# Scaling by X in halves of two units instead of four, with a wait of TensorE on each half

## The chip, the cores and the metric

The kernel runs on the 8 cores of one Trainium2 chip. Each core computes one of the eight batch entries, with the same program and without talking to the others. The metric is the device time in microseconds of the slowest core. All rows shown are of that core (core 4) in one profiled execution.

## The reference

The block is one layer. Per batch entry: 4096 positions of width 1024, in float32.

```python
h = rmsnorm(x, norm_g); proj = h @ w_in                      # 5632 columns
q, k, v, z_a, u_b, v_b, z_b, g_a, g_b = split(proj)
y_a = stick_breaking_attention(q, k, v) * silu(z_a)          # 8 heads of 64
y_b = spatial_gating(gelu(u_b), gelu(v_b), ...) * silu(z_b)  # 128-position chunks
x = x + (sigmoid(g_a)*(y_a @ w_up_a) + sigmoid(g_b)*(y_b @ w_up_b)) @ w_out
return rmsnorm(x, final_norm_g)
```

The attention of a query `t` over keys `s < t` is `z = q.k/8`, `log_keep = log_sigmoid(-z)`, `log_stick` the sum of `log_keep` over the keys between `s` and `t`, and `w = exp(log_sigmoid(z) + log_stick)`, then `w @ v`.

## The kernel before, in words

**The work.** Two bodies of work share the engines. The first is the fills: part A (norm, transposes, and the projections to q, k, v and z_a, for all 8 tiles of 512 positions) and then part B (the gating branch, the merge gates, the up projections and the output projection, tile by tile). Each fill is a product of TensorE into one of three PSUM banks (`ps5` to `ps7`), emptied by ScalarE or VectorE. The second is the attention, in 32 chains (8 query tiles of 512, by 4 pairs of heads). It runs beside the fills.

**The attention.** A chain is cut into superblocks of G times 128 keys, G being 4, 8, 12 or 16, and a superblock into G units. For a unit, `pe_z` multiplies keys by queries into a PSUM pair (L810, on the diagonal also L816), and ScalarE's `act_sig` writes the sigmoid as one slot of a ring of 28 slots, 1024 float16 columns each (L1040). VectorE's `dve_pr` makes running products over the units of the superblock (L1390, 500 in all). ScalarE takes the logarithm of the last product (L1050), `pe_c` sums logarithms over the keys (L826), and `act_x` exponentiates that into a buffer X (L1056), one of four. There are 576 units in 76 superblocks.

**The step that is changed.** `dve_x` (L1398) multiplies ring slots by X. One instruction takes four neighbouring slots, 4096 columns, X being read four times. There are 144 of these, one for each group of four units. `pe_o` (L844) then multiplies the four slots of a group by differences of v, eight matmuls in all, summed in the bank OB over the whole chain. It waits once, ahead of its first matmul, for the group's scaling (`v_x`), and tells at its end that the four slots are free (`t_o`); `act_sig` waits for `t_o` before it writes a slot again. When a chain is done, `dve_y` (L1413) reads OB, and the next chain's first `pe_o` waits for it (`v_y`).

**What sets the order.** Each engine runs its instructions in order. Which stream is next is written out in four tables, `PE_ORDER`, `ACT_ORDER`, `DVE_ORDER` and `SP_ORDER`, as letters with counts, and `follow` takes the next item of the stream named. For TensorE `f` is half a fill (four matmuls in most), `a` a step of the attention (one unit's `pe_z`, or a `pe_c`), and `o` one `pe_o`. For ScalarE `e`, `r` and `a` are emptied banks, the rest of the fills' work, and the attention. For VectorE `p`, `x` and `y` are running products, scalings and chain ends, `e` and `r` the fills' work. For SP, whose queue issues the loads and most stores, `f` is what the fills need, `q`, `z` and `d` are the attention's loads of q, z_a and the differences of v, and `y` its stores. The steps of `PE_ORDER`'s attention stream are in a fixed sequence of 652 (576 units and 76 superblocks), called ticks here. `BY_VECTOR` lists banks that VectorE empties in ScalarE's place.

Of the kernel before, what the change touches and what calls it, by code (L numbers as in the profile page):

```python
# [32 lines left out]


PE_ORDER = unpacked(
    "43f2a2f3a3fa22f2a5f2a10f2a2f2a4f2a10f2a4f2a4f2a4f2a8fafa4faoa2f2a2fo2f2a2fo2a3fo2a3f2a2f2a4f2a4f2a5f"
    "3ao2aoa2o10f2a2f2a4fafa3f2a2f2a3f2a7f2a3fa2fa2f2o2afo2a3fo2f2a5f2a3f2a2f2a7f2a2f2a5f3o2a3f2a3f2a3f2a"
    "4fafa6f2a4f2afo4f2aof2a3fo2a2f2a3f2a7f2a2f2a4f2o2a3f2a3fo2a3f2a3f2a3f2a5f2a2f2a4f2o2a3fo2a3f2a3f2a2f"
    "2a2f2a3f2a6f2a3f2afo2f2ao2fo2a3fo2a3f2a2f2a2f2a5f2a9f2a2f2a4f2o2ao2ao8a3f2a3fafa2f2a4f2o2a3f2o2a3f2a"
    "3f2a2f2a2f2a6f2a2f2afo2fo2a3f2o2a3f2a2f2a4f2a3f2a5fo2a3f2o2a2f2a6f2a6f2a2fao3f2a3fo4a3f2a3f4a2o2afo"  # L40
    "2a2f2a3f2a3fa2f2a5f2o2a3f2a3f2a3f2a6f2a2f2ao3fo2a3fo2a2f2a2f2a3f3a2f2o2a3f2a3f2a3f2a7f2a2f2aoafa4f2o"
    "2a2f2a6f2a7f2a2faof2a3fo2a3f2af4a4f2af2a4fo2a3f2o2a3f2a2f2a2f2a4f3a3f2o2a3fo2a3f2a3f2a3f2a4f4ao2fo2a"
    "fo2a3f2a4f2a2f2a5fa2f2afaofa3f2o2a3f2a4f2a7f2a2f2a2f2a2of2a3fo2a2f2a2f3a3fa3faf2a5f2o2aof2a3f2a3f2a"
    "3f2a6f2af2ao2f2a3f2o2a3f2a2f2a2f2a4faf2a3fo2a4f2o2a3f2a4f2a2f4a2f2a3f2a4f2o2a3fo3a4fa4f3a3fafa2fa4f"
    "3ao2f2afo2a2fo2ao3afa2f2a4f4aofo2a3fo2a3f2a3f2a3f2a2f2a3f3af2o2a3f2o2a3f2a3f2a3f2a2f2a4f2a3f2a5fo2a"
    "3f2o2a2f2a6f2a3f2a6f2a5f2a2fao3fo2afo2aoafa2f2af4a5f2a2f2a5f2o2a3fo2a3f2a3f2a2f2a2f2a3f2a5fa2f2a3f2o"
    "2a3f2o2a3f2a2f3afa2f2a3f2a6f2a2f2a2foaoa3fo2a3fo2a3f2a6f2a4f2a3f2a2f2a2fao3fo2afo2ao7afa3f2a3f2a2f2a"
    "4f2o2a3f2o2a3f2a3f2a2f2a2f2a3f2a5faf2a3f2o2a3fo2afo2a3f2a2f2a3f2a3f2a6fafa2f2a2o2a2f2a3f2o2a4f2a3f2a"
    "5f2a3f2a4fa2f2ao2f2a2fo2aoao8afa5fa2fa2f2aoao2a3fa2o3f2a6fa6f4o32f")
ACT_ORDER = unpacked(  # L50
    "2re2re2r3er2er6erer3ae2aea4er3ere2a2e2aere2are2ae2a3e2aere2aere2a2eae3aer5araeae5ae2are2ae2a2er2a2e"
    "9ara3e2ae2aer2ae6aereae3a2e6aer2ae2re3aerae2ae2ar6aeaere3a2e3ar2a2rea2e4aer2aeaer9aereae3ae2ar2e2ae"
    "2a2e4ae4ae4ae6a2e4ae2ae2ae2ae4ae4aeaea2e2ar2ear2e3a3r2are2ra2eae3rear2e3a2e2are3reae19aeae3a2e4a2e4a"
    "e6aere4a2e8ar3ar2ar3a2era2era3era2e2r2aea2e2ra2eae2r2ar2a2er2arare5a3er6ae2ae5aeae2ae2ae2ae6aere2ae"
    "2ae4ae4ae6ar3ar3ar2a2e3a2r2eaere2a2e2ra2e2rea2e2rerae2aeaer2a2r2a3earae2ae10ae2ar2ae2ae6a2e2ae2ae3ar"
    "ae2ae6ae7ar3ar3ar2a2ear2a3e2re2a2e2r2a4ra2ereraer4ae2a2e2r2ae2a3er3arae7aeae4a2e4aear5a2e4a2e4ae2ae"
    "7arar3ar3a2e6ar2e2ara2rae2a3ra3e2ra2eae3r2aer2e2area2eaer3aer12ae6ae4a2e4aear3ae4ae4a2e4a2e8ar3ar2ar"
    "3a2era2era2r2ae3ra2e2rea2e3re3aea2e2rae4a3ear2ae3ar8aeae2ae2ae2ae2ae4arar3a2e2ae2ae8ar6ar2ara2e2ara"
    "2e2ae2r2e2a2e2ra2e2rea2e3r4ar2er3aea2erer2ae2ae16aeae3aer4a2e4ae2ae4a2e2ar4ar6ar2ar5ara2e4ar2ae2ra2e"
    "ra2r2e2a3e2ra2eae3r2area2e2aea2e2r2ar2are19a3e2aea2e2ae2a5e4r")  # L60
DVE_ORDER = unpacked(
    "6re3re4rer3e2re2r7e2r2e2re2pepep3e2r2erer2p2ep2e6r2e2pe2repe2p2epe2rpeprerp2epep3erx2eryx2erxyexrepy"
    "pepy3p2r3pe2rp2e2p3xyrx2eryp5epepr2er2pepepe2prpex2e2xey2rxerepyrper2per2prepe2per2erp2exe2xr2py2pe"
    "2pe2re2p2rerepep2erx2erx3exrperepy3pe4p2rp2exrx2erexpe2pe2pype2p2epepe2p2exex2ex4py2pepepepe2pepepep"
    "3exexe2xpr3pryr3pe3r2pe3r2pe7rpe9rperp6r2e2r2xr2x3rpy2rp2rp2rprp4e3rprpe2pepr2pxpx2e2xpr2py2p2epr3pe"
    "per2pep2er2x2e2xr2py2p2eperpeprpepererexexexr2p2r2p2erprp3rp7rprxe3rxe3rprprpy3rp4rerprp3rp3rp3rp3r"
    "2xexrp2rp2rpr3p2er2erp2rp2exrx2eprpy4p2er2p3eprxexexr3pepepr3p2er2x2eprpy2pepepe2re2pererprx2r2e2xp"
    "3r2p4rp3r2p4re3rpe9rp4rx2erx2rpre2ryp2rp2rp2rp2r2pr2p4e3rprpx2e2xr2epepr5pepeprpe2xexpr3peypeperpepe"
    "pr2p2er3x2epr3pepeprepre2pe2rep2rx2e2xrp3ryp4rpre2rep8rper2prp3rp4rprp3r2xerx2rp3re2rp2re2rp2rprp4e"
    "3r2prpe2per3x2epry5p2epr2pep2eprxexexr5p2epr3p2er2epre2xexeper2pyrerpeprprpr2pr3p2eprxe2re2x4rp3rpre"  # L70
    "p4re2rprprp3rp4rpe2rp3rp4rerp3rerp4rxrx2e2xepe2ry2rpepepr5pepeprpxp2x5p2epr2p3epr3p2er4x4pyp2eprpep"
    "2erpeprpe2pererexexexr2p2r2p2e2r3pe3rpe4rp3rpre6rerp8rp4rxer3x2rp3rey2rp2rp2rpe2rpr2p4e3rprpepexrpx"
    "2expr5pepepr3pepeprepep2eprxexe2xprepypep2e2r2pe4peprepre2peperx2rx2e2x2rprp2r2p4rp3rpre6reper2prp3r"
    "p4rerp4rp2rp2rxer3x2rp2ry2rp2rpr2pepr3e2rpr2pepeprpxpx2e2xper3p2epr5peper3pepepre2x2e2xpr3epyrp2epr"
    "2pe2pe2per2perpreprepxrx2r2e2xe2p3r2prp3rp3rprep3rpe3rprp4rp4rpe2rp7rx2erxe2x2rpy2rp2rp2rpr2pepr3e2r"
    "2pr2pxp3x11p4xy2er3er2er2er2er2er2erer3e2r2ere3r2e2r")
SP_ORDER = unpacked(
    "29fq4d3fq5fq6fq3f4d4fq4fy6fyfzfyz2f4dqy2zq3fyf2d2fzyfz6fq4fy2fz3f2dyq2fz10f2dyqz13fqf2dfy2fz3fqf2dyf"
    "z10f2dyqz10f2dqyfz5f2dqyfz2f2dyfqz3fdy3fzfq2f2d2fdy4fzqf2d2fdyz3fq2d4fdyz3fq2d6fdyfz2f2dq2fdyfz4f2dq"
    "3fdyfz5f2dq3fdyz3f2dq4fdyz4f2dq6fdyfzf2dfq2fdyfz6f2dq6fdyfz2f2dfq3fdy3fz4f2d5fdy3f2d5fdy5f2d8fdy9f")  # L80
# [1496 lines left out]
```

## Time and profile before

| what | before |
|---|---|
| runs (us) | 1541.71, 1624.25, 1636.65; median 1624.25 |
| profiled execution: time, span of the slowest core (us) | 1547.02, 1542.6 |
| spans of the other cores in it (us) | 1512.8 to 1538.9 |
| busy, PE / DVE / ACT | 1347.5 / 1196.8 / 1141.2 us |
| busy share of the span, PE / DVE / ACT | 87% / 78% / 74% |

The span runs from the core's first to its last instruction; the execution's own time has a further 4.4 us around it. PE is TensorE's matmuls, PEld its weight loads, DVE VectorE, ACT ScalarE, SPq the queue of SyncE. A busy share is an average over stages, and matmuls are pipelined, so that busy times of matmuls in a timeline overlap a little.

### The profile page before, as it was taken

What the parts mean: (1) busy time and instruction counts of PE and PEld (TensorE: products, weight loads), DVE (VectorE), ACT (ScalarE), POOL (GpSimd) and SP (SyncE); (2) the same over time, 40 slices, a digit from 0 to 9 for tenths busy, and PEclk for the clock granted to TensorE, in tenths of its full rate; (3) what the DMA queues carried; (4) which work ended last, traced back from release to release, by engine and by line L of the source; (5) the groups of instructions that cost most, each with busy time, mean ns of one, the idle gap of its engine ahead of it and who ended that gap; (6) DMA issues with size and microseconds to landing.
All of it is one profiled execution on the core that took longest, in us unless ns stands there. A gap on an engine that the chain in (4) does not pass through costs nothing.

```text
span 1542.6 us, 26810 instructions; the slowest of 8 cores (1512.8 to 1542.6 us)
## 1 busy us (share of the span) xinstructions
PE 1347.5 (87%) x7409; PEld 566.1 (37%) x7543; DVE 1196.8 (78%) x1677; ACT 1141.2 (74%) x1420; POOL 144.7 (9%) x153
## 2 busy tenths in 40 slices
...
GB/s 221 159 164 176 170 142 122 152 188 127 111 187 85 170 187 124 104 165 179 131 112 199 147 102 155 175 118 99 152 177 135 114 197 141 109 162 157 151 143 96
DMA packets 95103, 227.79 MB, mean 148 GB/s; under 512 B 24816, under 2 KB 56048, under 8 KB 87792
## 3 DMA queue, kind: packets, MB, share of 16 engines
...
## 4 chain that ended last, share of the span: by engine, by line
PE 55%; issue 11%; ACT 11%; DVE 10%; DMA 10%; SPq 1%; POOL 1%; DVEq 0%; ACTq 0%; POOLq 0%
PE ps L744 11%; PE lp L810 7%; PE ps L844 7%; PE ps L697 6%; PE ps L767 5%; PE ps L777 5%; ACT ring L1040 4%; DMA U<-x 4%; DVE ring L1398 4%; PE ps L737 3%; PE lp L826 3%; PE ps L731 3%; PE ps L700 2%; DMA U<-w 2%; ACT L L1050 2%
## 5 line engine op out<-in xcount | busy, mean ns | idle before, releaser
L1040 ACT ACTIVATE ring<-lp 128x1024 f16<-128x1024 f32 x576 | 565.2, 1028 | 183.5 <-PE lp L810 135.4
L1390 DVE TENSOR_TENSOR ring<-ring 128x1024 f16<-128x1024 f16 x500 | 342.3, 687 | 100.4 <-ACT ring L1040 88.6
L1398 DVE TENSOR_TENSOR ring<-ring,X 128x4096 f16<-128x4096 f16 x144 | 325.4, 2285 | 49.5 <-ACT X L1056 49.4
L810 PE MATMUL lp<-q,kT 64*128 64x512 bf16 x1152 | 214.6, 416 | 52.1 <-ACT ring L1040 41.0
L744 PE MATMUL ps<-U 128*128 128x512 bf16 x993 | 244.5, 387 | 14.1 <-DVE U L1130 4.4
L697 PE MATMUL ps<-U 128*128 128x512 bf16 x739 | 179.6, 390 | 13.0 <-DVE U L1236 3.7
L844 PE MATMUL ps<-ring,dvb 128*64 128x512 f16 x1152 | 153.2, 398 | 27.9 <-DVE ring L1398 27.2
L744 PEld LDWEIGHTS ps<-U 128*128 128x128 bf16 x1024 | 94.6, 99 | 147.4 <-issue 51.9
L767 PE MATMUL ps<-U 128*128 128x512 bf16 x486 | 124.2, 393 | 17.6 <-DVE U L1313 6.2
L810 PEld LDWEIGHTS lp<-q,kT 64*128 64x128 bf16 x1152 | 68.3, 138 | 188.9 <-issue 186.4
L777 PE MATMUL ps<-U 128*128 128x512 bf16 x498 | 117.7, 383 | 5.0 <-DMA U<-w_s 3.5
L737 PE MATMUL ps<-U 128*128 128x512 bf16 x496 | 114.8, 379 | 2.3 <-issue 1.0
L697 PEld LDWEIGHTS ps<-U 128*128 128x128 bf16 x768 | 72.4, 100 | 107.9 <-issue 35.6
L1474 POOL TENSOR_TENSOR st<-st,nh 128x1 f32<-128x1 f32 x32 | 24.2, 755 | 814.4 <-DVE st L1371 814.2
L844 PEld LDWEIGHTS ps<-ring,dvb 128*64 128x64 f16 x1152 | 59.9, 112 | 109.1 <-issue 77.1
L1056 ACT ACTIVATE X<-lp 128x1024 f16<-128x1024 f32 x76 | 75.7, 1018 | 26.7 <-PE lp L826 26.7
L1283 DVE TENSOR_TENSOR U<-ps,U 128x512 f16<-128x512 f32 x116 | 77.4, 685 | 19.4 <-PE ps L767 18.4
L826 PE MATMUL lp<-L,cstb 128*128 128x512 f16 x272 | 75.9, 402 | 18.2 <-ACT L L1050 17.9
L1050 ACT ACTIVATE L<-ring,tiny 128x1024 f16<-128x1024 f16 x76 | 84.5, 1143 | 2.5 <-DVE ring L1390 2.0
L767 PEld LDWEIGHTS ps<-U 128*128 128x128 bf16 x512 | 47.7, 100 | 82.7 <-issue 35.6
L777 PEld LDWEIGHTS ps<-U 128*128 128x128 bf16 x512 | 47.8, 98 | 69.5 <-issue 17.5
L737 PEld LDWEIGHTS ps<-U 128*128 128x128 bf16 x512 | 47.5, 98 | 63.1 <-issue 10.2
...
## 6 DMA issues: line engine op xcount, KB each, us to landing
...
```

What stands on the lines that cost most here:

```text
L697: ins = e.matmul(ps, lhsT=W1[:, c, col:col + 128], rhs=hT1[t % 2][:, c, :], start=(c == 0), stop=(c == 7))
L737: ins = e.matmul(ps, lhsT=w[:, c, m * 128:(m + 1) * 128], rhs=hT3[:, c, :], start=(c == 0), stop=(c == 7))
L744: ins = e.matmul(ps, lhsT=w[:, o + c * 128:o + (c + 1) * 128], rhs=hT3[:, c, :], start=(c == 0), stop=(c == 7))
L767: ins = e.matmul(ps, lhsT=w[:, o + c * 128:o + (c + 1) * 128], rhs=(ya3 if kind == "pa" else gs3)[:, c, :], start=(c == 0), stop=(c == 3))
L777: ins = e.matmul(ps, lhsT=mT3[:, c, b * 128:(b + 1) * 128], rhs=w[:, c, :], start=(c == 0), stop=(c == 7))
L810: ins = e.matmul(ps[:, hh * 512:(hh + 1) * 512], lhsT=kT[HP[hh], p, base + i:base + 128 * G:G], rhs=qb[ch % 4][HP[hh], :], start=True, sto ...
L826: ins = e.matmul(ps[:, hh * 512:(hh + 1) * 512], lhsT=nLater if j == s else nOnes, rhs=Lb[j % 3][:, hh * 512:(hh + 1) * 512], start=(j == ...
L844: ins = e.matmul(OB[HP[hh], :], lhsT=dvb[b % 2][:, r0 + i, hh * 64:(hh + 1) * 64], rhs=ring[:, slot(k), hh * 512:(hh + 1) * 512], start=fi ...
L1040: e.activation(out=ring[:, slot(k), :], in_=ZP[TICK["z", k] % 2], func=AF.Sigmoid, scale=-0.125).then_inc(a_sig, 1)
L1050: e.activation(out=Lb[s % 3], in_=ring[:, slot(kl), :], func=AF.Ln, bias=tiny).then_inc(a_ln, 1)
L1390: e.tensor_tensor(out=ring[:, slot(k), :], in0=ring[:, slot(k - 1), :], in1=ring[:, slot(k), :], op=ALU.mult).then_inc(v_pr, 1)
L1398: e.tensor_tensor(out=ring[:, k:k + 4, :], in0=ring[:, k:k + 4, :], in1=Xb[s % 4].unsqueeze(1).to_broadcast([128, 4, 1024]), op=ALU.mult). ...
```

## The change

`dve_x` scales two slots per instruction instead of four, so there are 288 of 2048 columns instead of 144 of 4096. `pe_o` stays one step of eight matmuls, but waits for the first half ahead of its first matmul and for the second half ahead of its fifth. `act_x` counts in halves when it waits for a buffer X to be free. All four order tables are new. They hold the same number of each letter, except that `x` stands 288 times in `DVE_ORDER`. `BY_VECTOR` is as it was.

```diff
     def pe_o(e, g):
-        e.wait_ge(v_x, g + 1)
         for k in range(4 * g, 4 * g + 4):
+            if k % 2 == 0:
+                e.wait_ge(v_x, k // 2 + 1)
             s, i = UNITS[k]
@@ act_x
         if s >= 4:
-            e.wait_ge(v_x, (SBS[s - 4][3] + SBS[s - 4][2]) // 4)
+            e.wait_ge(v_x, (SBS[s - 4][3] + SBS[s - 4][2]) // 2)
@@ dve_x
-        s = UNITS[4 * g][0]
-        k = slot(4 * g)
+        s = UNITS[2 * g][0]
+        k = slot(2 * g)
         e.wait_ge(a_x, s + 1)
         e.wait_ge(v_pr, PR[SBS[s][3] + SBS[s][2]])
-        e.tensor_tensor(out=ring[:, k:k + 4, :], in0=ring[:, k:k + 4, :],
-                        in1=Xb[s % 4].unsqueeze(1).to_broadcast([128, 4, 1024]), op=ALU.mult).then_inc(v_x, 1)
+        e.tensor_tensor(out=ring[:, k:k + 2, :], in0=ring[:, k:k + 2, :],
+                        in1=Xb[s % 4].unsqueeze(1).to_broadcast([128, 2, 1024]), op=ALU.mult).then_inc(v_x, 1)
@@ dve_scalings
-        for g in range(NGRP):
+        for g in range(2 * NGRP):
             dve_x(e, g)
@@ the ends of PE_ORDER, DVE_ORDER and the start of SP_ORDER
-    ... a3fa2o3f2a6fa6f4o32f
+    ... a6fa2fo4f3o32f
-    ... 2pr2pxp3x11p4xy2er3er2er2er2er2er2erer3e2r2ere3r2e2r
+    ... 2rprx4e2rx2r6x8p8xy2er3er2er2er2er2er2erer3e2r2ere3r2e2r
-    29fq4d3fq5fq6fq3f4d4fq4fy6fyfzfyz2f4dqy ...
+    29f4d2q8fq3fq6f4d3fq5fy4fyz3fzyf4dy2fzq ...
```

## Rows read from the trace of the kernel before

**Rows 1.** The page's busy table: engine, busy us, share, instructions.

```profile
PE 1347.5 (87%) x7409; PEld 566.1 (37%) x7543; DVE 1196.8 (78%) x1677; ACT 1141.2 (74%) x1420; POOL 144.7 (9%) x153
```

**Rows 2.** Busy time from 400 to 1500 us; then clock, DMA share, GB/s.

```profile
400.00:1500.00 1100.00, 984.79 (x5330) 403.36 (x5422) 934.00 (x1319) 878.32 (x1086) 89.72 (x72) 0.96 0.42 144
```

**Rows 3.** The chain that ended last: shares of the span by engine and line.

```profile
PE 55%; issue 11%; ACT 11%; DVE 10%; DMA 10%; SPq 1%; POOL 1%; DVEq 0%; ACTq 0%; POOLq 0%
PE ps L744 11%; PE lp L810 7%; PE ps L844 7%; PE ps L697 6%; PE ps L767 5%; PE ps L777 5%; ACT ring L1040 4%; DMA U<-x 4%; DVE ring L1398 4%; PE ps L737 3%; PE lp L826 3%; PE ps L731 3%; PE ps L700 2%; DMA U<-w 2%; ACT L L1050 2%
```

**Rows 4.** Waits, whole span: engine, line, releaser, us in total, times, longest.

```profile
ACT ring L1040 <- PE lp L810: 135.4, 109, 4.4
DVE ring L1390 <- ACT ring L1040: 88.6, 91, 9.9
DVE ring L1398 <- ACT X L1056: 49.4, 30, 5.1
PE lp L810 <- ACT ring L1040: 41.0, 49, 7.8
PE ps L844 <- DVE ring L1398: 27.2, 25, 2.1
PE ps L767 <- DVE U L1313: 6.2, 4, 2.7
PE ps L744 <- DVE U L1130: 4.4, 5, 1.9
PE ps L777 <- DMA U<-w_s: 3.5, 3, 2.1
PE ps L744 <- DVE ring L1398: 1.8, 1, 1.8
```

**Rows 5.** Groups by line: busy us and mean ns, idle before and its releasers.

```profile
L1398 DVE TENSOR_TENSOR ring<-ring,X 128x4096 f16<-128x4096 f16 x144 | 325.4, 2285 | 49.5 <-ACT X L1056 49.4
L1390 DVE TENSOR_TENSOR ring<-ring 128x1024 f16<-128x1024 f16 x500 | 342.3, 687 | 100.4 <-ACT ring L1040 88.6 <-DVE ring L1390 1.2
L844 PEld LDWEIGHTS ps<-ring,dvb 128*64 128x64 f16 x1152 | 59.9, 112 | 109.1 <-issue 77.1
```

**Rows 6.** Timeline at the last chain: start, us, instruction, idle before it.

```profile
1489.73 8.90 DVE L1398 TENSOR_TENSOR ring<-ring,X 128x4096 f16<-128x4096 f16 x4 [5.07 <-ACT X L1056]
...
1495.26 2.78 PE L844 MATMUL ps<-ring,dvb 128*64 128x512 f16 x24
...
1498.77 1.05 PE L844 MATMUL ps<-ring,dvb 128*64 128x512 f16 x8 [0.73 <-DVE ring L1398]
1500.14 0.75 DVE L1413 SCALAR_TENSOR_TENSOR U<-ps,vls,za 128x512 bf16<-128x512 f32 x1 [1.51 <-PE ps L844]
```

**Rows 7.** Timeline of VectorE, two neighbouring instructions.

```profile
1448.01 0.68 DVE L1390 TENSOR_TENSOR ring<-ring 128x1024 f16<-128x1024 f16 x1
1448.61 0.75 DVE L1413 SCALAR_TENSOR_TENSOR za<-ps,vls,za 128x512 bf16<-128x512 f32 x1
```

**Rows 8.** Timeline of one group whose output products wait, VectorE and TensorE.

```profile
1436.13 2.29 DVE L1398 TENSOR_TENSOR ring<-ring,X 128x4096 f16<-128x4096 f16 x1
...
1438.67 1.05 PE L844 MATMUL ps<-ring,dvb 128*64 128x512 f16 x8 [1.52 <-DVE ring L1398]
```

**Rows 9.** Timeline of TensorE: output products between other work, none waiting.

```profile
1442.07 1.90 PE L744 MATMUL ps<-U 128*128 128x512 bf16 x8
1443.90 1.05 PE L844 MATMUL ps<-ring,dvb 128*64 128x512 f16 x8
1444.89 0.65 PE L810 MATMUL lp<-q,kT 64*128 64x512 bf16 x4
1445.47 1.05 PE L844 MATMUL ps<-ring,dvb 128*64 128x512 f16 x8
```

**Rows 10.** ScalarE's table loads by the line ahead of which they stand.

```profile
L1050 ACT ACT_TABLE_LOAD x43 | 55.2, 1283 | 3.7 <-DVE ring L1390 3.0
L1040 ACT ACT_TABLE_LOAD x17 | 21.8, 1283 | 11.3 <-PE lp L810 11.1
```

**Rows 11.** Waits of SP's queue, whole span.

```profile
SPq L603 <- PE ps L767: 323.1, 56, 12.4
SPq L635 <- PE ps L844: 234.8, 39, 17.2
```

More of the change, by code:

```diff
@@ L35 @@
 PE_ORDER = unpacked(
[L36 to L49, printed above, removed]
-ACT_ORDER = unpacked(
[L51 to L60, printed above, removed]
@@ L61 @@
-DVE_ORDER = unpacked(
[L62 to L76, printed above, removed]
@@ new lines @@
+    "43f2a2f4a4f2a24f2a12f2a2f4a14f2a4f2a4f2a4f2a8f2a3fa2foa2fo2a4fof2a2fo2a3f2a4f2a2f2a3f2a4f2a4f3aoao2a"
+    "o4fo6f2a2f2a4f2a4f2a2f2a3f2a7f2a3fa2fa2f2o2afo2a6fo2a3f2a4f2a2f2a7f2a2f2a5f3o2a3f2a3f2a3f2a4fafa6f2a"
+    "4f2a3f2o2a4fo2a3f2a3f2a4f2a4f2a2f2a4fo2a3f2o2a3f2a3f2a3f2a3f2a5f2a2f2a4f2o2a3fo2a3f2a3f2a2f2a2f2a3f"
+    "2a6f2a3f2a3foaoa2fo2a3fo2a3f2a2f2a2f2a5f2a9f2a2f2a4f2o2ao2ao6a3f2a2f2a4f2a2f2a3f2o2a3f2o2a3f2a3f2a2f"
+    "2a2f2a6f2a2f2ao3fo2a3f2o2a3f2a2f2a4fafa2f2a5f2o2a3fo2af2a2f2a8fa2f2ao2fo2a4f2a2fafa3f2a6f4a2o2ao5a2f"
@@ new lines @@
+    "a3f2a2fa2f2a3f2o2a3f2a3f2a5f4ao3fo2a3fo2a2f2a2f2a3f3ao2a2fo2a3f2a3f2a4f2a2f2a4fo2a3f2o2a2f2a2f2a3fa"
+    "3f2a3f2o2a2f2a2fa3fa4f2a3f2a4f4ao2f2o2a2f3a2fafa2f2afa4faf2a3f2o2a3fo2a3f2a3f2a3f2a4f4ao2fo2a3fo2a3f"
+    "2a2f2a2f2a4fa2f2a5f2o2a3fo2a4f2a2f4af2a2fo2a4f2o2a3f2a7f2a3f2a2fafafaf2afo3fo2afo8a5f2a2f2a5fo2a3f2o"
+    "2a3f2a2f2a2f2a5fa2f2a3f2o2a3fo2a3f2a3f2a3f2a2f2a4fafa2f2a5f2o2a3fo2af3afa3f2a2f2a5faf2ao2f2o2a2fo2a"
+    "4f4a2f2a2f2a6f4a2o2ao3a3f2afaf2a2f2a4f3aofo2a3f2o2a3f2a3f2a3f2a3f2a3f4ao2fo2a3fo2a3f2a3f2a2f2a2f2a4f"
@@ new lines @@
+    "a2f2a4fo2a3f2o2a3fo2a3f2a5f2a4f2a5f2a2f2ao2fo2a2fof2af2a4f2a2f4a3f2a3fa2f2a5f2o2a3f2o2a3f2a3f2a3f2a"
+    "3f2a3f2a4f4ao3fo2a3f2o2a3f2a2f2a2f2a4f2a3f2a5fa2f2aoafa4f3o2a4f2a3fa4fa3f2a3f2a2f2a6f4a2o2ao2ao4a3f"
+    "2a2f3afa5faf2a5f2o2f2o2a4f2a3f2a3f2a3f2a3f2a3f2a6f2af2aoao2aoao8f2a3f2a3f2a2f2af2a2fa4fo2a4f3o2a2f2a"
+    "4f2a4f2a2fafaf2a5f2af2a3f2a6f2o2a4f2o2a3f2a6fa2fo4f3o32f")
+ACT_ORDER = unpacked(
+    "2re2re2rer4er5er2er4ae2ae2a5er2er3e2a2er4aere2a3e2aere2aere2a2eae3ae5arareae5aeraeae2ae2aeraeae9ara"
+    "3e2ae2are2ae6aereae3a2e6are2ae2re2ae2are3aear6aeaere3a2e3ar2a2rea2e4aer2aeare7aeareae4ae2ar2e2ae2a2e"
+    "4ae4ae4ae6a2e4ae2ae2ae2ae4ae4aeaea2e2ar2ear2e3a3r2are2ra2eae3rear2e3a2e2are3reae19a2e2ae2ae2ae2ae4ae"
+    "6aere2ae2ae8ar3arar4a2e2ar2era2er2a3ea4r3e2a2e2raraeareaeararea2e5a3er14ae2ae2ae2ae6aer2ae2ae4ae4ae"
+    "4ae2ae8ar2ar2ar7a4eare2r2a2e2a2e2ra2r3e2a2e2rerareae6ara3e2r2ae2ae10aer2ae2ae2ae2ae2ae6ae3arae2ae2ae"
+    "7arar2ar4a2e6ar2ar2eaer2ea2re3a3r2erea2rer2area2e4aea2e2re2ar2ae13aeae2ae2ae2ae3ar3a2e2ae2ae2ae2ae8a"
+    "r3arar4a2e3a2ra2e2a2r3aera4r3e4a3e2r2ar2area2e3area2e5aerer16a2e4ae2ae2ae2ar2ae6ae2ae2ae2ae2ae7ar3ar"
+    "4ar2a2er2ear2a2rea3ra2r3e3aer2aere2rae2a2e3aer2eaeare3ar7aeae3a2e4a2e4arar7a2e2ae2ae7ar3ar3ara2e3a2r"
+    "2eaea2erar2era3e2ra2ea2rar2a2r2e2area2e5a2ere16ae2ae2are2a2e2ae2ae2ae2ae3ar5ar6a2r4ar4a2e3a2rarer2e"
+    "2a2r2e2a2r3e2a2ere2r2area2e3aer2e2a2rare7a2eaeae2a2e2ae2a5e4r")
```

23 lines of the change are left out of this document (20 added, 3 removed).

## The prediction

> **What bounds the kernel now.** I read the busy table first. TensorE is busy for 87% of the span, VectorE 78%, ScalarE 74% [rows 1]. From 400 to 1500 us, past the start and ahead of the tail, TensorE is busy for 984.8 of 1100 us, VectorE for 934.0 and ScalarE for 878.3 [rows 2]: 90%, 85%, 80%. TensorE is the nearest to a bound, with 115 us idle in that stretch, and VectorE comes close behind. The chain of waits says the same: TensorE 55% of it, ScalarE 11%, VectorE 10%, and the scaling L1398 alone 4%, some 62 us [rows 3]. The waits show what a scaling keeps standing. The output products L844 waited for it 25 times, 27.2 us together, 1.09 us on the average, and one fill product 1.8 us [rows 4]. So 119 of the 144 groups found their scaling done. This sum of 29.0 us is the most that can come straight from an earlier release. The largest waits are others: ScalarE for scores, 135.4 us, and VectorE for sigmoids, 88.6 us [rows 4]; the change leaves both of these alone, except through the order.
>
> **VectorE, cost of the halves.** The columns are the same, 144 x 4096, so what is added is the fixed part of 144 more instructions. A scaling of 4096 columns lasts 2285 ns, a product of 1024 columns 687 ns, same types and same operation [rows 5]. The line through these two gives 2048 columns 687 + (2285 - 687)/3 = 1220 ns. Durations overlap, however. Four scalings in a row take 8.90 us [rows 6], so one follows another after (8.90 - 2.285)/3 = 2.205 us, and a product of 1024 columns is followed after 0.60 us though it lasts 0.68 [rows 7]. On this pitch a half takes 0.60 + (2.205 - 0.60)/3 = 1.135 us, and two halves 2.27 us, 0.065 us more than a whole. That is 144 x 0.065 = 9.4 us more of VectorE. From below, no fixed part at all is nothing added (a gain is excluded, the columns are the same). From above, halves that cost as much as four single products would take 4 x 0.60 = 2.40 us, 28 us in all. I take 9.4, since the rows on either side of 2048 columns lie on one engine with one operation. What of it counts: the scaling stands in the chain for 62 of its 325 us, 19%, so 0.19 x 9.4 = 1.8 us. If VectorE's cover (TensorE's own work) were gone it would be all 9.4.
>
> By the durations alone the added work would be 144 x (2 x 1220 - 2285) = 22 us, 4.2 us of it in the chain. The Trainium skill ("VectorE: DVE Perf Modes", The TRN2 errata) says that the SBUF latency is laid bare between instructions, so that one large tile pays it once and small ones each time, which speaks against this change. The same page's tier table gives 1224 ns for a tensor_tensor of 2048 bf16 columns; with it, as an estimate, the durations grow by 23 us. The trace agrees that there is a fixed part, 154 ns in the durations [rows 5], but shows some 80 ns of it covered by the neighbour [rows 7].
>
> **TensorE, gain of the early half.** Take the group that waited at 1436 us [rows 8]: scaling begins, 2.29 us later it is done, 0.25 us after that the eight matmuls begin, and they take 1.05 us, so 3.59 us from the start of the scaling. In halves: the first is done at 1.22, its four matmuls run from 1.47 to 2.00; the second is done at 1.135 + 1.22 = 2.36, its matmuls run from 2.61 to 3.13. That is 0.46 us sooner, and 0.61 us of the wait now stands in the middle of the step. 25 such waits give 11.4 us, no more. Where nothing waited, nothing is gained. Of TensorE's time 55% is in the chain [rows 3], so I take 0.55 x 11.4 = 6.3 us.
>
> **The new wait in the middle.** TensorE runs in order: behind the fifth matmul stand the next scores (L810) and fills, and for the scores waits ScalarE, which already lacks them for 135.4 us [rows 4]. The wait costs nothing where the second half was done already. That the split alone costs time is bounded by the weight load, 112 ns [rows 5], laid bare once in each group: 16 us. I take nothing, since steps that each begin with a wait follow one another now without idle time [rows 9]. A gain from it is excluded.
>
> **Chain ends.** In the last chain four scalings run in a row, and the last group's products follow [rows 6]. In eight halves that is 7 x 1.135 + 1.22 = 9.17 us instead of 8.90, and then 0.53 us of matmuls instead of 1.05: 0.25 us sooner, counted once, for the end. After it both tables have `32f` of TensorE with nothing of the attention between, so the tail from 1500 us on stays as it is.
>
> **The tables.** They are moved everywhere, so I went through both letter by letter with the sequence of items. Switches of ScalarE between sigmoid and logarithm or exponential are 87 in each, as many as the table loads (43 ahead of the logarithm, 17 ahead of sigmoids of the ring at 1283 ns [rows 10], 27 at other lines), so nothing changes there. In 107 of 144 groups the two halves stand side by side in VectorE's table; in 37 something is put between them. In TensorE's table the mean distance from a superblock's `pe_c` to its `pe_o` falls from 4.34 to 3.92 steps of attention and from 5.55 to 5.33 half fills: output products come some 0.3 us earlier, less than the 1.07 us by which their first half does. In 16 superblocks instead of 9 no fill stands between the `pe_c` and the first `pe_o`. From tick 250 to 625 the fills stand up to 25 half fills behind their old place (at tick 450, 733 instead of 751), and by the last tick both are at 1021. That shifts work between stretches, 25 x 0.97 us at the most, and it is made up in the last 27 ticks, 40 half fills instead of 20. In SP's queue the first loads of v's differences now stand ahead of the first loads of q, and the weights' loads stand behind both. That queue waits long, 323 us for fills and 235 us for output products [rows 11], but TensorE waited for weights just 3.5 us [rows 4], so I count nothing, and all of 3.5 again if it doubles. For the orders as a whole I count nothing; as bounds I take a quarter of TensorE's 115 idle us either way, 29 us, which is a choice.
>
> **Sum.** 1547.0 (the profiled execution, span 1542.6 and 4.4 around it) + 1.8 - 6.3 - 0.25 = 1542 us. The three runs shown have a median of 1624.25 and go from 1541.71 to 1636.65. The profiled execution is 4.8% below the median and beside the lowest, so the sum answers to the lower runs. A median that fell among upper runs would be some 5 to 6% higher, for both kernels alike. The chances below compare like with like.
>
> **Rivals.**
> - *Bare second waits (slower).* The output products are now planned close behind their scalings, and TensorE stands in the middle of a step for up to 1.135 - 0.53 = 0.61 us, where it used to run fills. In all 144 groups that is 88 us: 1635. It passes 31 us, 2%, from 51 groups on, twice those that wait now. For it: the shorter distances and the 7 more superblocks without a fill between. Against it: 119 groups have slack today, and the distances fell by less than the half is earlier. At 60 groups, 37 us: 1584. Chance 0.10.
> - *VectorE becomes the bound (slightly slower).* At 85% in the middle stretch [rows 2] all of the 9.4 to 28 us may count, nothing being gained: 1556 to 1575, mostly within 2%. The rule of the pages above would do this. Chance 0.17, of it 0.03 over 2% where it meets worse orders.
> - *Queued work gets through (faster).* Emptied banks no longer stand behind 2.2 us of scaling. If all of 29.0 us goes, and the waits of fills for VectorE (6.2 and 4.4 us [rows 4]) with it, that is 40 us: 1507. It needs VectorE to put urgent work between halves, and that happens in 37 groups only. Chance 0.08.
> - *It does nothing.* The halves stand side by side and most groups have slack: 1547. Chance 0.20.
>
> **How the numbers follow.** The forecast, 1542, has 0.45. Faster by over 2% (what a measurement of this kernel tells from no change) is the third rival, 0.08. Slower is the first and a part of the second, 0.13. The rest, 0.79, is within 2%. On the level of the profiled execution the range would be 1515 to 1575, by the bounds of the orders and of VectorE. Two of the three runs shown lie near 1630, so a median there is too likely to be left out, and the range goes to 1640 (the highest run shown is 1636.65).
>
> **What would show it.** Right: L1398 twice as often, near 1220 ns; its busy time up from 325 to some 335 to 350 us; TensorE's waits for it below 27 us in total but more in number, none over 1.2 us; table loads 87; the last chain end to the end of the span still 42 us. Bare second waits would show as over 50 waits of L844 for L1398. VectorE as the bound would show as a share of L1398 in the chain well over 4%, with L1390 less idle for sigmoids. The prediction is wrong if TensorE's idle time from 400 to 1500 us leaves 85 to 145 us, which can come from the orders alone.

## The result and the profile after

The change made the kernel slower by 1.5%. The time is 1566.3 us (median of 4 runs, 1562.34 to 1569.21), and the ratio to the kernel before is 1.0148, with a 95% interval of 1.0113 to 1.0183. Timed once more, beside an experiment below, the ratio was 1.0126 (1.0080 to 1.0172). The forecast was 1542 us, 5 us less than the profiled execution of before; the measured direction is the other one. The medians shown for before (1583 us here) lie above the time of an undisturbed run, since in some executions one die runs slower; the ratios leave those out, and undisturbed runs of before lie near 1542 us.

The page of the kernel after, whose slowest core is core 5: the span, the busy table, the chain of waits by engine and by line, and the two groups that answer to [rows 5].

```profile
span 1567.7 us, 27520 instructions; the slowest of 8 cores (1551.1 to 1567.7 us)
...
PE 1371.3 (87%) x7543; PEld 560.8 (36%) x7543; DVE 1208.0 (77%) x1821; ACT 1144.3 (73%) x1420; POOL 142.0 (9%) x153
...
PE 54%; ACT 13%; issue 10%; DVE 10%; DMA 10%; SPq 1%; POOL 1%; DVEq 1%; ACTq 0%; POOLq 0%
PE ps L745 11%; PE lp L811 7%; PE ps L698 6%; PE ps L846 6%; PE ps L768 5%; ACT ring L1042 5%; PE ps L778 4%; DVE ring L1400 4%; DMA U<-x 4%; PE ps L738 3%; PE ps L732 3%; PE lp L827 3%; PE ps L701 2%; DMA U<-w 2%; ACT L L1052 2%
...
L1392 DVE TENSOR_TENSOR ring<-ring 128x1024 f16<-128x1024 f16 x500 | 342.3, 687 | 100.3 <-ACT ring L1042 88.4
L1400 DVE TENSOR_TENSOR ring<-ring,X 128x2048 f16<-128x2048 f16 x288 | 336.4, 1219 | 61.0 <-ACT X L1058 61.0
```

The halves last 1219 ns each and take 336.4 us in all, 11 us more than the whole scalings of [rows 5]. No engine became the bound: the shares of the chain are those of [rows 3] within two points, and VectorE has 10% of it as before. The span grew by 25 us and the busy shares stayed within a point.

The waits of TensorE in the kernel after (line waiting, releaser, us in total, times, longest), which answer to [rows 4]; lines stand one or two higher:

```profile
PE lp L811 <- ACT ring L1042: 41.0, 43, 7.5
PE ps L846 <- DVE ring L1400: 20.9, 42, 1.1
...
PE lp L827 <- ACT L L1052: 18.9, 14, 4.5
PE lp L811 <- ACT X L1058: 9.5, 18, 1.0
PE ps L738 <- ACT U L913: 9.0, 8, 2.5
PE ps L732 <- DVE U L1290: 6.4, 4, 2.9
PE ps L745 <- DVE U L1132: 6.3, 9, 1.5
PE ps L778 <- DMA U<-w_s: 5.3, 5, 2.3
```

Output products wait less than before (20.9 us, not 27.2), more often (42 times, not 25), and never over 1.1 us, just as the halves should make it. Nothing in this view shows 25 us by itself. Small waits of fills have grown: L738 for ScalarE's L913 (0.8 us before, 9.0 now), L732 for L1290 (2.6 before, 6.4 now).

The last chain, VectorE's timeline of the kernel after, which answers to [rows 6]:

```profile
1514.92 9.17 DVE L1400 TENSOR_TENSOR ring<-ring,X 128x2048 f16<-128x2048 f16 x8 [5.07 <-ACT X L1058]
1525.17 0.75 DVE L1415 SCALAR_TENSOR_TENSOR U<-ps,vls,za 128x512 bf16<-128x512 f32 x1 [1.08 <-PE ps L846]
```

Eight halves take 9.17 us, which is the forecast to the hundredth, and the chain ends 10.25 us after they begin, against 10.41 before. From there to the end of the span are 42.5 us in both kernels. So everything was lost ahead of it: the last chain ends at 1525.2 us, not at 1500.1.

**Where it was lost.** Setting the starts of `dve_y` of the two slowest cores side by side, chain for chain (counted from 0), gives the delay of the attention. It is 10 to 13 us by chains 5 to 7 (212 to 262 us), 11 at chain 15, then falls to -5 at chain 28, and jumps from 7 at chain 30 to 25 at chain 31. The fills do the opposite: the first final norm of tile 1 comes 19 us late, of tile 4 30 us, of tile 6 33, of tile 7 25. In the new tables the attention stands ahead of the fills, by up to 27 half fills at the end of a chain, and what looks like time won in the attention is fills left undone, to be made up during the last chain. A meter that belongs to neither stream is the number of weight loads done. The slowest core of the kernel that has the split but the old tables (next section), then of the kernel after (columns: stretch, PE, PEld, DVE, ACT and POOL busy with counts, clock, DMA share, GB/s):

```profile
100.00:550.00 450.00, 403.79 (x2331) 173.24 (x2368) 326.74 (x476) 340.27 (x416) 35.96 (x47) 0.96 0.63 149
550.00:1000.00 450.00, 404.52 (x2177) 164.06 (x2214) 378.66 (x580) 364.05 (x451) 37.43 (x37) 0.97 0.43 148
1000.00:1450.00 450.00, 401.80 (x2165) 161.54 (x2202) 395.93 (x615) 358.81 (x450) 43.06 (x32) 0.97 0.43 146
```

```profile
100.00:550.00 450.00, 404.52 (x2342) 169.92 (x2340) 324.29 (x471) 334.41 (x410) 34.00 (x46) 0.96 0.61 146
550.00:1000.00 450.00, 406.03 (x2186) 162.01 (x2186) 373.25 (x567) 363.89 (x442) 38.56 (x33) 0.97 0.41 143
1000.00:1450.00 450.00, 400.50 (x2146) 157.71 (x2142) 384.22 (x587) 349.14 (x431) 38.36 (x34) 0.97 0.42 143
```

The count behind PEld is the one to read: 2368, 2214, 2202 against 2340, 2186, 2142, so 116 loads less in 1350 us at about 5 loads per us, 23 us of work. As a mean of the eight cores it is 49, 20 and 60 loads less in the three stretches, 129 in all. Each stretch loses, and none of them holds the whole loss. The granted clock is the same.

The idle time of TensorE doesn't show this. From 400 to 1500 us the kernel after has

```profile
400.00:1500.00 1100.00, 987.28 (x5363) 392.86 (x5360) 936.74 (x1435) 874.20 (x1076) 90.57 (x72) 0.97 0.41 142
```

that is 113 us idle against 115 in [rows 2]. But the core of [rows 2] has only 5330 matmul records for 5422 weight loads in that stretch, so its busy time is too small and its idle time too large. On the six cores of before whose records are complete TensorE idles some 103 us there, on the six of after 115. The weight loads are complete in every trace used here, 7543 on each core.

### The profile page after: what moved, and what is told of

Same layout as the page of the kernel before. It is cut to its first block, busy times and chain, and to the rows that moved or that the text cites. A ratio compares the mean times of both kernels' runs of the same rounds, so it can differ in the third digit from the quotient of the medians.

```text
span 1567.7 us, 27520 instructions; the slowest of 8 cores (1551.1 to 1567.7 us)
## 1 busy us (share of the span) xinstructions
PE 1371.3 (87%) x7543; PEld 560.8 (36%) x7543; DVE 1208.0 (77%) x1821; ACT 1144.3 (73%) x1420; POOL 142.0 (9%) x153
## 4 chain that ended last, share of the span: by engine, by line
PE 54%; ACT 13%; issue 10%; DVE 10%; DMA 10%; SPq 1%; POOL 1%; DVEq 1%; ACTq 0%; POOLq 0%
PE ps L745 11%; PE lp L811 7%; PE ps L698 6%; PE ps L846 6%; PE ps L768 5%; ACT ring L1042 5%; PE ps L778 4%; DVE ring L1400 4%; DMA U<-x 4%; PE ps L738 3%; PE ps L732 3%; PE lp L827 3%; PE ps L701 2%; DMA U<-w 2%; ACT L L1052 2%
## 5 line engine op out<-in xcount | busy, mean ns | idle before, releaser
L1400 DVE TENSOR_TENSOR ring<-ring,X 128x2048 f16<-128x2048 f16 x288 | 336.4, 1219 | 61.0 <-ACT X L1058 61.0
L745 PE MATMUL ps<-U 128*128 128x512 bf16 x1024 | 243.9, 383 | 10.3 <-DVE U L1132 6.3
L698 PE MATMUL ps<-U 128*128 128x512 bf16 x768 | 186.6, 394 | 12.1 <-ACT kT L889 4.8
L846 PE MATMUL ps<-ring,dvb 128*64 128x512 f16 x1152 | 156.5, 389 | 24.1 <-DVE ring L1400 20.9
L745 PEld LDWEIGHTS ps<-U 128*128 128x128 bf16 x1024 | 94.0, 98 | 143.7 <-issue 44.7
L768 PE MATMUL ps<-U 128*128 128x512 bf16 x512 | 126.8, 385 | 9.8 <-DVE U L1315 4.5
L738 PE MATMUL ps<-U 128*128 128x512 bf16 x512 | 122.9, 390 | 10.4 <-ACT U L913 9.0
L778 PE MATMUL ps<-U 128*128 128x512 bf16 x512 | 119.8, 383 | 6.2 <-DMA U<-w_s 5.3
L846 PEld LDWEIGHTS ps<-ring,dvb 128*64 128x64 f16 x1152 | 54.4, 109 | 116.5 <-issue 90.0
L738 PEld LDWEIGHTS ps<-U 128*128 128x128 bf16 x512 | 47.8, 99 | 77.7 <-issue 29.4
L768 PEld LDWEIGHTS ps<-U 128*128 128x128 bf16 x512 | 46.9, 98 | 75.2 <-issue 26.1
```

The lines of the kernel that those rows point to most:

```text
L698: ins = e.matmul(ps, lhsT=W1[:, c, col:col + 128], rhs=hT1[t % 2][:, c, :], start=(c == 0), stop=(c == 7))
L738: ins = e.matmul(ps, lhsT=w[:, c, m * 128:(m + 1) * 128], rhs=hT3[:, c, :], start=(c == 0), stop=(c == 7))
L745: ins = e.matmul(ps, lhsT=w[:, o + c * 128:o + (c + 1) * 128], rhs=hT3[:, c, :], start=(c == 0), stop=(c == 7))
L768: ins = e.matmul(ps, lhsT=w[:, o + c * 128:o + (c + 1) * 128], rhs=(ya3 if kind == "pa" else gs3)[:, c, :], start=(c == 0), stop=(c == 3))
L778: ins = e.matmul(ps, lhsT=mT3[:, c, b * 128:(b + 1) * 128], rhs=w[:, c, :], start=(c == 0), stop=(c == 7))
L1400: e.tensor_tensor(out=ring[:, k:k + 2, :], in0=ring[:, k:k + 2, :], in1=Xb[s % 4].unsqueeze(1).to_broadcast([128, 2, 1024]), op=ALU.mult). ...
```

## The experiments

A table of order can be kept while the split is made, so the two can be taken apart. Each ratio below is to the kernel before, timed on the same chip. In the diffs, `x` is a scaling, and "old" and "new" are the order tables of before and of after.

### The split alone

```diff
 dve_x, pe_o, act_x, dve_scalings: as in the kernel after
 PE_ORDER, ACT_ORDER, SP_ORDER: old
-DVE_ORDER: ... x ...   (old)
+DVE_ORDER: ... xx ...  (old, each x twice)
```

> The halves and the wait on each, with the order tables of before (each x of VectorE's table written twice). Theory O (the new orders cost the time): the split alone gives the forecast's sum, about 5 us less than before, ratio 0.995 to 1.001; TensorE's waits for L1398 fall from 27 us to 15 to 20. Theory S (the split costs it: the fixed part of 144 more instructions and the wait in the middle of a step): ratio near 1.015, 20 us more or nearly so.

> The split with the old tables once more, beside the kernel after on the same chip. If the split is worth what the sum said (5 us): ratio 0.995 to 0.999, its interval below 1. If it is worth nothing: 1.000 in the interval.

Measured: 0.9978 (0.9955 to 1.0001), and in the second run 0.9948 (0.9915 to 0.9981). The split is not what cost time. Alone it is worth a quarter to half a per cent, 3 to 8 us (the first interval still touches 1, the second doesn't), and it is faster than the kernel after. Of the two theories only the orders are left. The waits of TensorE in it:

```profile
PE lp L811 <- ACT ring L1042: 37.6, 47, 7.8
...
PE lp L811 <- ACT X L1058: 16.6, 14, 7.5
PE lp L827 <- ACT L L1052: 16.0, 15, 2.7
PE ps L846 <- DVE ring L1400: 12.1, 31, 1.1
```

Output products waited 27.2 us for scalings [rows 4]; now they wait 12.1 us in 31 waits. That is 15 us of waits less, more than the forecast's 11.4.

The kernel after was timed again beside this second run.

> The kernel after, on the same chip as the split with old tables. By the earlier runs 1.013 to 1.017, that is 1.5 to 1.9% over the split with old tables; the new orders alone then cost some 1.7% in the split kernel.

Measured: 1.0126 (1.0080 to 1.0172), 1.8% above the split alone beside it.

### Halves without the early release

```diff
 def pe_o(e, g):
+    e.wait_ge(v_x, 2 * g + 2)
     for k in range(4 * g, 4 * g + 4):
-        if k % 2 == 0:
-            e.wait_ge(v_x, k // 2 + 1)
 # old tables, each x twice
```

> Halves on VectorE, tables of before, but TensorE waits once, for both halves, ahead of the group's first matmul: the cost of the 144 more instructions alone. By the pitch 0.065 us each, 9.4 us of VectorE and 1.8 us of time: ratio 1.000 to 1.003, above the kernel with both waits by the gain of the early half (forecast 6 us, 0.4%). If the fixed part counts in full (154 ns each, 22 us): 1.014.

Measured: 1.0009 (0.9972 to 1.0047). The price of 144 more instructions is at most a few us. The 22 us of the fixed part in full (1.014) are excluded, since the interval ends at 7 us. TensorE waits for its scalings (L1399 here) 28.9 us in 26 groups, as before, and 12.1 us once it may start on the first half. So the waits show that the split gains by the early release, as the forecast's second term had it. The times agree (1.0009 against 0.9978 and 0.9948), but the first two intervals overlap, so they don't show it by themselves.

### The new tables without the split

```diff
 # the kernel before, all code unchanged
+PE_ORDER, ACT_ORDER, SP_ORDER: new
+DVE_ORDER: new, each pair of halves one x,
+  at the place of the second half (late) or of the first (early)
```

> The kernel before (whole groups of four, one wait) with all tables of after; each whole scaling stands where the second half stood. Theory O: ratio 1.015 or somewhat more, since the output products now wait for the whole (42 waits, 0.46 us longer each, 19 us at most); the last chain ends near 1525 to 1540 us. Theory S: near 1.000.

> As the one before, but each whole scaling stands where the first half stood, so that in 37 groups work that was between halves comes later. Theory O: as the late one within 0.3%. If what stands between halves is urgent for TensorE, slower than the late one by up to 37 x 1.1 us in waits, of which a few us count. Theory S: near 1.000.

Measured: 1.0354 (1.0307 to 1.0401) and 1.0358 (1.0310 to 1.0406). The new tables cost 3.5% where nothing else is changed, more than was expected. The place of the scaling within its pair makes no difference to the time. Output products are close behind their scalings in these tables, and with whole scalings this shows. The late kernel:

```profile
PE ps L844 <- DVE ring L1398: 60.3, 49, 2.5
PE lp L810 <- ACT ring L1040: 40.9, 43, 7.4
```

60.3 us in 49 waits, against 27.2 us in 25 before and 20.9 in 42 with halves. With the scaling early it is 36.2 us in 32 waits, and other waits are longer instead. So the two parts of the change are not independent. Under the new tables the split takes back 2.0% of the time, and 39 us of waits for scalings against the late kernel or 15 against the early one; under the old tables it is worth 0.2 to 0.5%. The new orders fit halves, and lose all the same.

### Which stretch of the tables

Up to some tick 225 both sets of tables come through the same counts again and again, so they can be joined at the end of chain 14, near 520 us.

```diff
 # the kernel after's code
+new_head: all tables new up to chain 14's end, old from there
+new_tail: old up to there, new from there
+new_head_old_sp: as new_head, SP_ORDER old throughout
```

> The kernel after, but with the new tables only up to the end of chain 14 (about 510 to 540 us; the cut lies where both tables hold the same number of each letter on each engine), and the old tables from there. Reading of the two traces: the kernel after loses some 11 us by chain 6 and keeps them to chain 15; the rest is lost between chain 16 and the end. If the losses are local to their stretch: 11 us over the split with old tables, ratio to before 1.004 to 1.007. If the orders of the head set up what is lost later: near 1.015. If the head's delay is given back later: 0.998.

> The converse: old tables up to the end of chain 14, the new ones from there. If losses are local: 14 us over the split with old tables, ratio 1.006 to 1.010, fills behind by some 25 half fills at tick 600 as in the kernel after. The two mixed kernels' losses should then add up to the kernel after's 26 us.

> The kernel with the new tables up to the end of chain 14, but with SP's old table throughout. With SP's new one it was 1.0047, against 0.9978 for old tables everywhere. If the new order of the loads at the start (v's differences ahead of q, weights behind) is what cost it: back to 0.998 to 1.000. If the engines' own orders did: 1.004 to 1.006.

Measured: 1.0047 (1.0012 to 1.0082), 1.0110 (1.0057 to 1.0163) and 1.0015 (0.9994 to 1.0036). Counted from the split alone at 0.9978 the head loses 0.7% and the rest 1.3%. Together this is 2.0%, and the kernel after lies 1.7% above the split. Within the intervals, some 0.4% on each part, the losses are local to their stretch and add up. SP's new order may be 0.3% of the head's 0.7%; the intervals overlap, so it isn't shown.

### Output products nearer and farther

```diff
 # split, old tables, PE_ORDER changed only
-... f o ...     +... o f ...   (earlier: 103 groups)
-... o f ...     +... f o ...   (later: 20 groups, none that ends a chain)
```

> The split with the old tables, but in TensorE's table each group's output products stand one half fill (some 0.95 us) earlier where a half fill stood right ahead of them: 103 of 144 groups. A test of the rival of bare second waits. If it holds (closer output products meet waits, which the fills do not fill): TensorE's waits for L1400 rise from 12 us in 31 groups to 50 us or more in over 60, time up by 10 to 30 us, ratio 1.005 to 1.02. If closeness itself is harmless: within 0.2% of the split alone.

> The split with the old tables, the output products standing one half fill later in the 20 groups where a half fill followed right behind them and the group doesn't end a chain. If the 12 us of waits left in the split with old tables count, some of them go: up to 5 us less than the split alone, ratio 0.994 to 0.998. Should ring slots or the next step then come late, no gain or a loss of 0.1 to 0.2%.

Measured: earlier 1.0096 (1.0056 to 1.0136), later 1.0080 (1.0048 to 1.0111). Both directions lose about 1%, the later one by moving 20 steps by less than a microsecond each, where a gain, or a loss of 0.2% at most, was expected. The rival's mechanism isn't it: with 103 groups moved nearer, the waits in the slowest core's trace are 17.7 us in 42 groups, not over 50. And the wait that is removed comes back elsewhere. The kernel with output products later:

```profile
PE ps L745 <- DVE U L1132: 14.6, 10, 2.3
...
PE ps L768 <- ACT U L927: 10.0, 7, 1.9
...
PE ps L846 <- DVE ring L1400: 4.0, 10, 0.5
```

The output products' waits fell from 12.1 to 4.0 us. But the fills that now stand ahead of them find their bank not yet emptied: L745 waits for L1132 14.6 us (5.5 in the split alone), L768 for L927 10.0 (6.3).

### Work between the halves

```diff
 # split, old tables
-DVE_ORDER: ... x x e ...     +DVE_ORDER: ... x e x ...   (80 groups; r as e)
 # the kernel after's tables
-DVE_ORDER: ... x e x ...     +DVE_ORDER: ... x x e ...   (all 37 gaps closed)
```

> The split with the old tables, but wherever a fill's item (an emptied bank or other work of the fills) follows a pair of halves on VectorE, it now stands between them: 80 groups. The prediction's rival of queued work that gets through. If it holds: TensorE's fills wait less for VectorE (48 us over the cores now), by some 80 times 1.1 us at the very most and a few us in truth, ratio 0.990 to 0.996. Against it stands that the second half comes 0.6 us later for the output products: their waits up from 13 us to 20 or more, and the two cancel, ratio 0.997 to 1.003.

> The kernel after, but in VectorE's table each second half stands right behind its first: the 37 gaps are closed. In the split with old tables 80 such gaps cost 0.9% and 18 us more waits of output products. In proportion 37 gaps cost 0.4%: ratio from 1.0148 to 1.010 to 1.012, output products' waits for VectorE from 22 us to 15 or less. If the gaps of the new tables were well placed (they let urgent fills through): no change or slower, up to 1.018, with fills' waits for VectorE above 52 us.

Measured: work put between, 1.0066 (1.0034 to 1.0098), 0.9% above the split alone. The fills' waits for VectorE fell as hoped (48 to 45 us, mean of the cores), but the output products' rose from 13 to 31 us. With the new tables' gaps closed, 1.0182 (1.0066 to 1.0299): not distinguishable from the kernel after. The interval is too wide to exclude the 0.4% back that was expected, but the waits don't show it: output products still waited 22 us for VectorE, not 15 or less, and fills 57 us instead of 52 (mean of the cores). That is the expectation's other branch, in which the gaps were well placed. So there is no sign that the gaps are what the new tables lose by.

### ScalarE's emptyings earlier

In the new tables ScalarE empties part B's banks on the average 0.63 attention steps (v and u) and 1.45 (z) behind the place at which TensorE fills them, in the old ones 0.44 and 1.10. The first pair of kernels moved each such emptying ahead of one attention step.

```diff
-ACT_ORDER: ... a e ...     +ACT_ORDER: ... e a ...
 # 67 places of the new table, 66 of the old
```

> The kernel after, but in ScalarE's table 67 emptyings of part B's banks, which the new table puts behind attention work that TensorE issues only after the fill, stand one attention step (1.0 us) earlier. Over the cores, the kernel after has 8.7 us more of TensorE's fills waiting for ScalarE than the split with old tables, and in the new tables the emptyings stand on the average further behind (0.63 against 0.44 steps for v and u, 1.45 against 1.10 for z). Theory P (the new orders lose by the sum of small TensorE waits, this one among them): fills' waits for ScalarE fall from 26 us to 18 or less, time down by 5 to 9 us, ratio 1.009 to 1.012. If the place of the emptyings is not what is late, or sigmoids for the scores come late instead: within 0.2% of the kernel after, or slower.

> The same step (66 emptyings one attention step earlier) on the split with the old tables, the control: there fills wait for ScalarE 18 us. If earlier emptying is good in itself: up to 4 us less, ratio 0.995 to 0.998. If the old tables are settled in this respect as they were for the output products, where a move either way lost 1%: ratio 1.002 to 1.01.

Measured: 1.0577 (1.0517 to 1.0637) and 1.0455 (1.0402 to 1.0508). This was a mistake of the design: the moves put sigmoids between a logarithm and its exponential, and each such place needs a table of functions loaded. The table loads of the second kernel, which answer to [rows 10]:

```profile
L1052 ACT ACT_TABLE_LOAD x43 | 55.2, 1283 | 3.7 <-DVE ring L1392 3.0
L1042 ACT ACT_TABLE_LOAD x24 | 30.8, 1283 | 9.5 <-PE lp L811 9.2
L1058 ACT ACT_TABLE_LOAD x19 | 24.4, 1283 | 0.3
```

The third line is new: 19 loads ahead of the exponential. All told there are 125 loads instead of 87, 49 us more of ScalarE, half of it on the path from `pe_c` to the scaling, and the time grew by 73 us against the split alone. The pair says nothing on the emptyings. It was repeated with only such moves as leave the loads at 87.

```diff
-ACT_ORDER: ... a e ...     +ACT_ORDER: ... e a ...
 # 40 places of the new table, 36 of the old; 87 loads in each
```

> The kernel after with 40 emptyings of part B's banks one attention step earlier in ScalarE's table, only such moves as leave the table loads at 87 (the earlier try had 123). If late emptyings are one of the causes: fills' waits for ScalarE from 26 us to 20 or less, ratio from 1.0148 to 1.009 to 1.012. If not, or if the scores' sigmoids come late for it: 1.013 to 1.02, TensorE's scores waiting more for ScalarE than 48 us.

> The same 36 moves on the split with the old tables, the control, again with 87 loads. If the old tables are settled: 1.000 to 1.006, against 0.998 without the moves; if earlier emptying is good in itself: 0.995 to 0.998.

Measured: 1.0188 (1.0081 to 1.0295) and 1.0114 (1.0023 to 1.0206). Under the new tables fills wait less for ScalarE (23 us instead of 26, mean of the cores), scores more (52 instead of 48), and the time doesn't fall. Under the old ones the moves cost 1.4%, from 0.9978 to 1.0114, with an interval of 0.9% either way.

### Three repairs at once

```diff
 # the kernel after's tables
+DVE_ORDER: gaps closed; ACT_ORDER: 40 emptyings earlier; SP_ORDER: old head
```

> The kernel after with three things at once: the gaps closed, the 40 emptyings earlier, and SP's old table up to the end of chain 14. If these are the causes and their parts add up (0.4 + 0.4 + 0.3): ratio 1.003 to 1.006. If it stays above 1.010, the loss is mostly in something else, the order of TensorE's own table (output products closer, fills up to 25 half fills behind).

Measured: 1.0269 (1.0149 to 1.0388). The repairs don't add up to anything; the kernel is no better than any of its parts, and likely worse. The expectation read a result above 1.010 as a loss that is mostly in something else, the order of TensorE's own table (output products closer, fills up to 25 half fills behind). That is where the evidence points, but it doesn't prove it. Moves by hand cost about 1% in the old tables too, so a repair by such moves can hide what it gives back. And no kernel had TensorE's new table alone.

### TensorE's waits, all kernels

For each kernel of the table, all waits of TensorE in the waits view were summed for each of the 8 cores and divided by 8 (us; waits put down to "issue" are left out of the sum; "fills" are all lines but scores, carries and output products). The span is the mean of the 8 cores in the same execution, and busy is the mean of TensorE's busy time over the cores whose matmul records are complete:

```
kernel                          span  sum  outputs<-DVE  fills<-DVE  fills<-ACT  scores<-ACT  busy  ratio
before                          1526  155      28            43          16          44       1353  1
split, old tables               1529  150      13            48          18          47       1361  0.9978
split, old tables, again        1522  144      13            48          15          45       1360  0.9948
halves, one wait, old tables    1534  159      31            44          18          44       1361  1.0009
after (split, new tables)       1561  176      22            52          26          48       1367  1.0148
after, again                    1551  171      22            52          23          46       1362  1.0126
new tables, no split (late)     1591  201      58            48          21          44       1373  1.0354
new tables, no split (early)    1579  193      38            54          24          45       1370  1.0358
split, old, outputs later       1538  159       6            62          20          46       1362  1.0080
split, old, outputs earlier     1541  155      21            48          16          47       1369  1.0096
split, old, work between        1544  163      31            45          17          43       1365  1.0066
split, new head                 1535  150      14            49          17          45       1369  1.0047
split, new tail                 1540  160      20            51          19          44       1360  1.0110
```

From the split alone to the kernel after, the mean span grows by 32 us: 26 us are more waits and 6 us are more busy time. In the second pair it grows by 29 us, of which 27 are waits. The 26 us are 9 for scalings, 9 for ScalarE's work, 4 for VectorE's work on fills, and the rest in threes and less. The new tail (11 us, all waits) and output products earlier (12 us: 5 of waits and 8 of busy time) close in the same way. Two rows don't fit this reading. The new head's waits don't grow, and its busy time grows by 8 us only through cores 4 and 5, which were granted a clock of 0.947 and 0.951 there where the others had 0.965 to 0.970. So this trace doesn't show by what the head loses its 0.7%. And the late and early kernels without the split differ by 20 us in the waits for scalings and not at all in the ratio.

## Why the prediction was wrong

**The step that failed** is "For the orders as a whole I count nothing; as bounds I take a quarter of TensorE's 115 idle us either way, 29 us, which is a choice." The orders cost some 26 us (1.0148 - 0.9978, of 1542 us), inside that bound, and they were more than the whole result. The value was put at nothing on no row, only because the counts looked alike; the bound, more than three times as large as all other terms together, should have had a rival of its own with a large chance. The likeliest case was then 5 us faster with 29 us of unknown beside it.

The sum's other terms, against the split alone and the trace of the kernel after:

- *Duration of a half*, 1220 ns: 1219 ns.
- *Eight halves in a row*, 9.17 us: 9.17 us, so the pitch of 1.135 us holds, and with it the 9.4 us of VectorE's work (busy time rose by 11). What this costs in time was put at 1.8 us; the kernel with halves and one wait gives 0.0009 x 1542 = 1.4 us, with an interval of 4 us down to 7 up. The rule weighed there, that each small tile pays again what one large tile pays once, holds for the work, but priced by the durations it came out too dear, at 22 us. The Trainium skill puts the overhead of one VectorE instruction on SBUF at some 60 ns of busy time and says that the profiled latency is about twice that, because half overlaps with the next one ("Perfetto Trace Analysis", Optimizing Scalar/DVE Operations). The trace agrees on the first, 65 ns on the pitch; in the durations it is 154 ns, somewhat more than twice.
- *Early half*, 11.4 us of waits and 6.3 us of time: 15 us of waits in the split alone, and 3 to 8 us of net time where the sum had 4.7. The same section of the Trainium skill says that breaking up instructions may help where VectorE isn't saturated but causes bubbles on other engines; the split with the old tables agrees, with VectorE busy for 78% of the span.
- *The wait in the middle costs nothing by itself*: supported, not shown. With both waits the kernel is no slower than with one (0.9978 and 0.9948 against 1.0009), where a weight load laid bare in each of 144 groups would be 16 us, 1%.
- *Table loads 87 in both*: 87 in the trace.
- *TensorE's 115 idle us* and the sign "leaves 85 to 145 us": a misreading, as the core shown lacks matmul records. On complete ones it was 103 us before and 115 after, so the number rose by 12 us and stayed inside the band while the kernel lost 25.
- *Tail of 42 us after the last chain*: 42.5 in both.

The rivals: *bare second waits* had the right sign and the wrong size, since 42 groups waited, fewer than the 51 from which it was to decide, and for less in total than before. Moving 103 groups nearer by hand didn't bring it out either. *VectorE as the bound*: not so, its share in the chain is 10% as before, the scaling's line stays at 4%, and the running products wait for sigmoids 88 us as before. *Queued work gets through*: tried directly, it cost 0.9%; the output products' waits for the held-up second half grew by 18 us, the fills' fell by 3. *It does nothing*: the split does a little.

In the reading of the tables two facts stood that point to a loss, and both were argued away. Neither is shown to be the whole of it. "output products come some 0.3 us earlier, less than the 1.07 us by which their first half does" compares with the half that comes early; the second half, which ends later than the whole did, gates the step as well, and the number of waits rose from 31 to 42 against the split alone, worth 9 of the 26 us. And "it is made up in the last 27 ticks, 40 half fills instead of 20" took the lag of the fills as a loan at no interest. Read at every tick the lag reaches 33 half fills (tick 487), not 25. The repayment came as planned: 20 more half fills in the last chain, 69 us instead of 51. But apart from it TensorE had done 23 us less work by 1450 us. Whether the lag caused that was not tried.

**What stays open.** The cause is shown to be the new orders, about a third of it in the head and two thirds in the rest, as the stretches are long. For the kernel as a whole it shows as waits of TensorE for several releasers; for the head alone it doesn't. It isn't shown which feature of the orders makes the loss. The three that were tried (gaps between halves, ScalarE's emptyings, SP's early order) gave nothing back together. What is left is the order of TensorE's own table, or the way in which the four tables fit each other as a whole. Both were argued from the small moves, and neither was tried by itself.
